# Last down products of a two-layer trunk cut by token thirds, the final norm on token rows, and three dense steps reordered

### Which function is being tuned?

```python
def rms_norm(x, g):
    xf = x.astype(jnp.float32)
    y = xf * lax.rsqrt(jnp.mean(xf * xf, axis=-1, keepdims=True) + RMS_EPS)
    return (y * g.astype(jnp.float32)).astype(x.dtype)

def conv_ffn(h, prev, w_a, w_b, conv_w, conv_b, w_down):
    a = h @ w_a
    g = h @ w_b
    a_ext = jnp.concatenate([prev.astype(a.dtype), a], axis=1)
    T = a.shape[1]
    conv = conv_b + sum(conv_w[j] * a_ext[:, j:j + T] for j in range(CONV_WIDTH))
    y = (jax.nn.gelu(conv) * g) @ w_down
    return y, a_ext[:, -(CONV_WIDTH - 1):]

# in decoder_trunk, for each layer
        x = x + o.reshape(B, T, D_MODEL) @ w_o[i]
        h = rms_norm(x, norm_ffn[i])
        ...
        x = x + y
    return (rms_norm(x, norm_final), ...)
```

### Which lines change?

The last down products of layer 1 are no longer made tile by tile over all tokens. The tokens are cut into 384, 384 and 264; for each third the 8 output tiles are made, one PSUM bank per product, with 6 banks in turn for the first six and 4 after that. DVE adds each to its columns of `xT`. When a third is complete, PE turns its three token blocks between the products of the next third; ACT squares a turned block from PSUM with a row sum and takes the root; DVE takes the reciprocal and multiplies the block by it and by the gain, held as a row on all partitions (a new DMA), into a row buffer of its own; SP stores it. The two old stages are gone. The first products of both layers' last down products that need only the ready half of the activations move ahead of the wait for the other half. In the first chunk of `ffn`, the `rows` transpose of half 0 moves behind b of half 0. In `project_qkv`, POOL's `w.low(1)` waits until the squares are summed up.

```diff
-                        w.low(pool, 1)
-                        pool.wait_ge(x.s_tot, KT - 1)
+                    pool.wait_ge(x.s_tot, KT - 1)
+                    w.low(pool, 1)
+                    if forget:
                         nc.gpsimd.memset(one[:, :], 1.0).then_inc(f_clear, 1)
-                    for s in range(2 if forget else 1, SLABS):
+                    for s in range(2, SLABS):
...
+        Y_TURNED, Y_SCALED = (0, 3, 6), (2, 5, 7)
...
+            CHUNK = 3 * P
+                y_sets = [psum[:, b:b + 2, :].rearrange("p b n -> p (b n)") for b in (6, 4, 0)]
+                def y_set(i):
+                    return y_sets[2 if i == ST else i % 2]
+                def sum_bank(j):
+                    return j % 6 if j < 6 else (j - 6) % 4
...
+                    if not more:
+                        sp.wait_ge(s_lo, 3 * END + 3)
+                        sp.dma_start(gain_row[:, :], row(norm_final).partition_broadcast(P)).then_inc(s_gain, 16)
+                        for i in range(ST + 1):
+                            n, tokens = y_rows(i)
+                            sp.wait_ge(s_y, i + 1)
+                            sp.dma_start(y_prompt[0, tokens, :] if i < ST else y_sample[:, 0, :], yrow[i][0:n, :]).then_inc(s_yout, 16)
...
+                            nc.scalar.activation(junk[0:n, :], y_set(i)[0:n, :], ACT.Square, accum_out=ystat[0:n, i, 0:1]).then_inc(s_ss, 1)
+                            act.wait_ge(s_ss, i + 1)
+                            nc.scalar.activation(ystat[0:n, i, 1:2], ystat[0:n, i, 0:1], ACT.Sqrt, scale=1.0 / D, bias=eps[0:n, :])\
+                                .then_inc(s_std, 1)
...
+                        for c in range(3):
+                            for t in range(KT):
+                                add_columns(c, t)
+                                if c >= 1 and t in Y_SCALED:
+                                    i = 3 * (c - 1) + Y_SCALED.index(t)
+                                    invert_root(i)
+                                    scale_rows(i)
+                        for i in range(6, ST + 1):
+                            invert_root(i)
+                            scale_rows(i)
...
+                    def last_down_products():
+                        pe.wait_ge(s_lo, number_down(END, True) + 1)
+                        pe.wait_ge(s_alo, 2 * END + 1)
+                        for t in range(2):
+                            pe.wait_ge(*((s_acopy, 2 * END + 2) if t == 0 else (s_gated, 2 * END + 2)))
+                            for part in range(3):
+                                down_part(t, 0, part)
+                        pe.wait_ge(s_ahi, 2 * END + 2)
+                        for t in range(2):
+                            for part in (0, 2):
+                                down_part(t, 1, part)
+                        pe.wait_ge(s_alo, 2 * END + 2)
+                        for t in range(2):
+                            down_part(t, 1, 1).then_inc(s_down, 1)
+                        for t in range(2, KT):
+                            pe.wait_ge(s_added, KT * END + t - 1)
+                            split_product(acc[t % 2], down_hi, down_lo, slice(t * P, (t + 1) * P), ACT_PARTS, 2).then_inc(s_down, 1)
...
+                    def turn_rows(i):
+                        n, tokens = y_rows(i)
+                        pe.wait_ge(s_added, KT * END + KT * (i // 3 + 1))
+                        if i >= 2:
+                            pe.wait_ge(s_y, i - 1 if i < ST else 0 + ST - 2)
+                        for t in range(KT):
+                            last = nc.tensor.transpose(y_set(i)[0:n, t * P:(t + 1) * P], xT[:, t, tokens], ident[:, :])
+                        last.then_inc(s_turn, 1)
...
+                    def final_products():
...
+                        for t in range(6):
+                            if t % 3 == 0:
+                                pe.wait_ge(*((s_acopy, 2 * END + 2) if t == 0 else (s_gated, 2 * END + 2)))
+                            for part in range(3):
+                                column_part(0, t, 0, part)
+                        pe.wait_ge(s_ahi, 2 * END + 2)
...
+                        for c in range(3):
+                            for t in range(6 if c == 0 else 0, KT):
+                                pe.wait_ge(s_added, KT * END + last_user(c * KT + t) + 1)
+                                for k in range(2):
+                                    for part in (0, 2, 1):
+                                        last = column_part(c, t, k, part)
+                                last.then_inc(s_down, 1)
+                                if c >= 1 and t in Y_TURNED:
+                                    turn_rows(3 * (c - 1) + Y_TURNED.index(t))
+                        for i in range(6, ST + 1):
+                            turn_rows(i)
...
-                        rows(i, 0, first)
+                            rows(i, 0, first)
                         pe.wait_ge(s_lo, 2 if first else 3 * i + 2)
                         if first:
                             pe.wait_ge(x.s_var, 1)
                         split_product(acc[1], w_hi[1], w_lo[1], slice(0, P), X_PARTS, KT).then_inc(s_b, 1)
+                        if first:
+                            rows(i, 0, first)
...
-                    down_products(END, True)
+                    if more:
+                        last_down_products()
+                    else:
+                        final_products()
...
-        norm_final_rows()
-        store_y()
```

More of the change, by code:

```diff
@@ L917, in _, with add_columns, invert_root, scale_rows @@
                     over_chunks(dve, body)
-                    for t in range(KT):
-                        add_down(END, t, t % 2)
[L920 to L924, removed]
+                    if not more:
+                        nc.vector.memset(eps[:, :], RMS_EPS).then_inc(s_gain, 16)
+                        def add_columns(c, t):
+                            j = c * KT + t
+                            a, b = chunks[c]
+                            dve.wait_ge(s_down, KT * END + j + 1)
+                            nc.vector.tensor_tensor(xT[:, t, a:b], psum[:, sum_bank(j), 0:b - a], xT[:, t, a:b], ALU.add)\
+                                .then_inc(s_added, 1)
+                        def invert_root(i):
+                            n, _ = y_rows(i)
+                            dve.wait_ge(s_std, i + 1)
+                            nc.vector.reciprocal(ystat[0:n, i, 2:3], ystat[0:n, i, 1:2]).then_inc(s_inv, 1)
+                        def scale_rows(i):
+                            n, _ = y_rows(i)
+                            dve.wait_ge(s_inv, i + 1)
+                            if i == 0:
+                                dve.wait_ge(s_gain, 32)
+                            nc.vector.scalar_tensor_tensor(out=yrow[i][0:n, :], in0=y_set(i)[0:n, :], scalar=ystat[0:n, i, 2:3],
+                                                           in1=gain_row[0:n, :], op0=ALU.mult, op1=ALU.mult).then_inc(s_y, 1)
+                        for c in range(3):
[8 more added lines that the diff above has]
+                            scale_rows(i)
@@ L925, in _ @@
+                    for t in range(KT if more else 0):
+                        add_down(END, t, t % 2)
+                        if t >= 1:
+                            nxt.dve_low(dve, t - 1)
+                        if 4 <= t < 7:
+                            nxt.dve_sum(dve, t - 3)
                     if more:
@@ new lines, in down_part, with column_part @@
+                    def down_part(t, k, part):
+                        w, r = ((down_hi, act_hi), (down_hi, act_lo), (down_lo, act_hi))[part]
+                        for c in range(CG):
+                            last = nc.tensor.matmul(acc[t % 2][:, c, 0:NG], w[:, k, t * P:(t + 1) * P], r[:, k, c * NG:(c + 1) * NG],
+                                                    start=(k == 0 and part == 0), stop=(k == 1 and part == 1))
+                        return last
+                    def column_part(c, t, k, part):
+                        w, r = ((down_hi, act_hi), (down_hi, act_lo), (down_lo, act_hi))[part]
+                        a, b = chunks[c]
+                        return nc.tensor.matmul(psum[:, sum_bank(c * KT + t), 0:b - a], w[:, k, t * P:(t + 1) * P], r[:, k, a:b],
+                                                start=(k == 0 and part == 0), stop=(k == 1 and part == 1))
@@ L975, in _ @@
                     over_chunks(pe, body)
-                    down_products(END, True)
+                    if more:
+                        last_down_products()
+                    else:
+                        final_products()
             return nxt, dict(acc=((s_added, KT * CHUNKS - 1), (s_added, KT * CHUNKS)), scratch=(s_down, KT * CHUNKS))
[L981 to L1017, removed]
-                        nc.vector.scalar_tensor_tensor(out=xT[:, k, :], in0=xT[:, k, :], scalar=gain[:, k, 4:5],
```

(1 more changed line is left out.)

82 lines of the change are left out of this document (40 added, 42 removed).

### Where does the old version spend its time?

The page is one execution under the profiler, slowest core; times in us unless marked ns, Lnnn a source line. Parts: engine busy times, 40 slices in busy tenths (PEclk is TensorE's granted clock), DMA queues, the critical chain, the costliest instruction groups (busy, mean ns, idle before and its releaser), DMA issues. The chain is left out here.

```text
span 2999.2 us, 49605 instructions
## 1 busy us (share of the span) xinstructions
PE 2737.8 (91%) x18934; PEld 2549.4 (85%) x18934; DVE 1438.2 (48%) x2053; ACT 927.1 (31%) x1385; POOL 999.2 (33%) x579
## 2 busy tenths in 40 slices
PE   6979978799999999999898888887999999999994
PEld 5976656599999999999797766666999999999993
DVE  6147778744434334333623555775443433334336
ACT  3038766532211111111311555444221111121211
POOL 2226657522232322222211545564132222222220
PEclk9989989999999999999899999898999999999997
DMA  2113304321111111111111333243111111111101
GB/s 103 57 48 98 91 20 117 97 70 30 56 42 56 43 55 42 42 42 43 48 55 44 96 103 89 73 145 94 43 43 57 42 42 42 42 42 55 43 29 57
DMA packets 177556, 182.69 MB, mean 61 GB/s; under 512 B 31927, under 2 KB 167569, under 8 KB 177334
## 3 DMA queue, kind: packets, MB, share of 16 engines
q1 hardware_dynamic: 175086, 172.14, 18.6%
q10 hardware_dynamic: 2304, 8.39, 0.9%
HBM read 171.67 MB, written 8.99 MB: 60 GB/s over the span
## 5 line engine op out<-in xcount | busy, mean ns | idle before, releaser
L334 PE MATMUL psum<-x_hi,w_hi 128*128 128x344 f32 x2688 | 579.4, 324 | 4.2 <-issue 2.7
L334 PE MATMUL psum<-x_lo,w_hi 128*128 128x344 f32 x2688 | 572.8, 321 | 0.0
L334 PE MATMUL psum<-x_hi,w_lo 128*128 128x344 f32 x2688 | 570.6, 321 | 0.0
L334 PEld LDWEIGHTS psum<-x_hi,w_hi 128*128 128x128 f32 x2688 | 453.2, 189 | 7.0 <-issue 4.2
L334 PEld LDWEIGHTS psum<-x_lo,w_hi 128*128 128x128 f32 x2688 | 456.9, 190 | 0.0
L334 PEld LDWEIGHTS psum<-x_hi,w_lo 128*128 128x128 f32 x2688 | 451.0, 189 | 0.0
L867 DVE TENSOR_TENSOR xT<-psum,xT 128x1032 f32<-128x1032 f32 x176 | 216.9, 1232 | 286.7 <-PE psum L334 286.7
L854 POOL TENSOR_TENSOR act_lo<-gate,act_hi 128x1032 fp32r<-128x1032 f32 x44 | 106.2, 2413 | 716.9 <-ACT act_hi L825 716.9
L713 POOL TENSOR_TENSOR w_lo<-raw,w_hi 128x2048 fp32r<-128x2048 f32 x44 | 203.3, 4621 | 421.7 <-ACT w_hi L709 421.7
L1771 POOL TENSOR_SCALAR rows<-rows,stat 128x128 f32<-128x128 f32 (+7 forms) x128 | 219.7, 1725 | 236.5 <-DVE stat L1478 235.9
L875 DVE TENSOR_TENSOR a_pad<-psum,rstd 128x1032 f32<-128x1032 f32 x44 | 54.3, 1233 | 385.3 <-PE psum L334 385.3
(11 more groups left out here) (216 smaller groups left out, 4180.6 us busy)
## 6 DMA issues: line engine op xcount, KB each, us to landing
kpage<-in_cache_k_dram SPq DMA_DIRECT2D x256, 128.0 KB, 2.1
vpage<-in_cache_v_dram SPq DMA_DIRECT2D x256, 128.0 KB, 2.1
raw<-in_ffn_w_a_dram SPq DMA_DIRECT2D x22, 1024.0 KB, 5.1
raw<-in_ffn_w_b_dram SPq DMA_DIRECT2D x22, 1024.0 KB, 5.2
raw<-in_ffn_w_down_dram SPq DMA_DIRECT2D x22, 1024.0 KB, 4.9
raw<-in_w_qkv_dram SPq DMA_DIRECT2D x10, 1024.0 KB, 5.0
ncum<-ncum_scratch ACTq DMA_DIRECT2D x16, 512.0 KB, 3.9
raw<-in_w_o_dram SPq DMA_DIRECT2D x6, 1024.0 KB, 4.9
```

What stands on the lines that cost most here:

```text
L334: last = nc.tensor.matmul(out[:, c, 0:NG], w[:, k, cols], r(k)[:, c * NG:(c + 1) * NG], start=(k == 0 and part == 0), stop=(k == kt - 1 an ...
```

### How long did it take before?

| | us |
|---|---|
| median of 3 runs | 2994.78 (2993.74 to 3006.15) |
| the profiled execution: time | 3000.88 |
| its span on the core | 2999.2 |
| mean granted TensorE clock, as a share of 2.4 GHz | 0.961 |
| PE busy | 2737.8 (91%) |
| DVE busy | 1438.2 (48%) |
| POOL busy | 999.2 (33%) |
| ACT busy | 927.1 (31%) |

### What did the forecast say?

PE, busy 91% of the span, was taken as the bound, so gains come from its pauses and the tail without products. 47.8 + 15.3 + 14.2 + 2.3 = 79.6 us off the 2994.78 median gave 2915, range 2906 to 2932.

### What happened to the run time?

Change in run time: -2.5%.

The changed kernel takes 2921.89 us (median of 4 runs, 2919.79 to 2922.68); the kernel before, run beside it, takes 2995.69 (4 runs, 2993.74 to 3006.15). The ratio is 0.9747, with an interval of 0.9734 to 0.9761: faster by 2.5%. The profiled execution after takes 2921.74, its span is 2920.0 (before: 2999.2), and its mean granted clock is 0.972 (before 0.961).

What follows compares the result with a forecast made beforehand.

Steps and rivals of the forecast that it cites:

- Part A: Last stage of layer 1: early down products and norm by token blocks beside products gain 47.8 us, bounds 44 to 49.5.
- Part B: First `ffn` chunk, both layers: `rows` behind b takes PE's wait off b, gaining 15.3 us, bounds 13 to 15.6.
- Part C: Passage from layer 0 to layer 1: early down products and later `w.low(1)` gain 14.2 us, bounds 11 to 15.
- Part D: Start of the kernel: the same `w.low(1)` move frees the sums of squares, gaining 2.3 us, bounds 1.5 to 2.4.
- 1 (tables): Last stage: alternating square and root reload ACT's tables, 11 us less gain, 2926 us; chance 0.06.
- 2 (lower level in the last stage): Last stage: pauses between thirds and turns drop PE to its lower clock, giving 2933 us; chance 0.08.
- 3 (waits only moved): Parts B, C and D: reorderings only move the waits and give nothing, 2947 us; chance 0.09.
- 4 (a budget of clock): Whole run: PE's clock is granted as a budget, so its mean falls; slower, say 3015 us; chance 0.02.

Runs made afterwards that it cites:

- e8: Kernel after, with token block 7 turned into free PSUM banks so that it no longer waits for block 5's scaling; 2924.67 us, ratio 0.9746.
- e6: The kernel before, file unchanged, run and profiled again for the spread of its stages; 2998.51 us.
- e2: Kernel after, with the `rows` transpose of half 0 put back ahead of product b in the first `ffn` chunk, both layers; 2935.64 us, ratio 0.9782.
- e4: Kernel after, with POOL's `w.low(1)` put back ahead of the sums of squares, in both layers; 2931.96 us, ratio 0.9771.
- e5: Kernel after, plus an unused one-column gelu on ACT before the squares of blocks 1 to 8, forcing two table loads per block; 2936.64 us, ratio 0.978.
- e7: Kernel after, with layer 1's last down products waiting for both halves of the activations before the first one; 2928.31 us, ratio 0.9755.
- e3: Kernel after, with layer 0's last down products waiting for both halves of the activations at their start; 2931.06 us, ratio 0.9759.

### Why was the prediction right, and where it was off?

**The total.** Against the profiled execution the sum gave a span of 2919.6; it was 2920.0. That it came within 0.4 is in part luck: the parts A to D came out 1.7 above the forecast together (D with the 0.4 that isn't the change's), and attention and the other stages that no edit touches took 2.1 of it back. The stated time came out 6.9 below the median measured, and most of that comes from the last step, the subtraction from the median of three runs (2994.78) instead of the profiled 3000.88. In the two later comparisons the kernel before had medians of 3001.32 and 3001.13 (7 runs each), near that profiled time. So the gain by medians depends on the comparison: 73.8 in the result, whose four runs of the kernel before hold those three, and 76.5 for e8, which differs from the kernel after by 0.4; the profiled pair gives 79.2. e6 shows where two executions of one kernel differ (the start and the attention); that the three runs were low for that reason is not shown, since there is no profile of them.

**Part A**, 47.8 forecast, 49.4 measured, inside its bounds. The order of the waits was as described: a pause only for `gate`, PE as the pace in the last two thirds, one table load, no lower level. The size was off in PE's work: the last product ended 26.9 us after `gate`, not 28.6. A turn between products costs 0.9 (as from 2908.22 to 2909.01, 0.79 to 0.85 in the six turns, and 0.09 for the slow first product behind it), not the 1.10 that a turn by itself lasts in the earlier trace rows: 6 x 0.2 = 1.2. A product of 264 columns costs 0.122, near the lower end of my two, not 0.13: 0.4. The 10.0 from there to the end were as forecast: a root took 0.29 instead of 0.19, and fewer handoffs made up for it. (The chain of the earlier trace rows ends 2.2 us before the span does, not 3.4, which is where its last copy begins; the sum used the right 2.25.)

**Part B**, 15.3 forecast, 15.1 measured, and 14.8 when e2 took it back.

**Part C**, 14.2 forecast, 13.35 measured. DVE sets the pace, as said: its last sum ended 34.9 us after `gate` instead of 34.4, since three sums take 3.90 and not 3.7 and the first addition began 0.15 later. The rest came after the sum over squares: 1.37 until the product starts, which the forecast had at 1.3, and 11.6 for the product instead of 11.3.

**Part D**, 2.3 forecast, 3.0 measured, beyond the bound of 2.4. That bound was the pause of one execution. e4, which has the old order, paused 2.84 at the same place: PE's product, relative to DVE's sums, ended half a microsecond sooner there than in the profile of before. In e6 it ended 1.2 sooner, the pause was 3.54, and PE fell to its lower level. A pause that depends on the race of two engines at the start isn't a constant, and the bound should have allowed for it. Counted from the start of DVE's last low part, the variance came 12.8, 12.8 and 14.4 us later in the three profiles of the old order (before, e4, e6) and 9.4 to 10.0 in the seven of the new: D gains between 2.7 and 5.0, and 3.0 is one draw of that.

**Rivals.** 1 (tables): one load in the last stage, and e5 shows what the others would have cost, 11.8 with their gelus. 2 (lower level in the last stage): granted 1.00 from 2880 to 2910, with a pause of 1.23 and turns that change banks between groups of products. The rule of the Trainium skill that spoke for it ("TensorE: Matmul & The Clock Gate", section "A second HAM failure mode: psum-queue depth-cycling") did not show here; e7 shows that a longer pause does bring the lower level. 3 (waits only moved): e2, e3 and e4 each lose what their part had gained. 4 (a budget of clock): the mean rose from 0.961 to 0.972.

**Left open.** Why the attention stages vary by 4 to 6 us between executions was not tried. What still pauses PE in the dense stages is the low part of the first `w_o` slab at the two output projections; it stands in the view of waits of the kernel after (waited for, us in total, times, longest):

```profile
PE psum L335 <- POOL w_lo L384: 18.7, 2, 10.0
```

### What carries over to other kernels?

A tail that works on whole tensors after the last product can be cut along another axis, here tokens, so that all but its last pieces stand beside products; then its length is that of one piece's chain, and the engine with the longest queue per piece has to be checked by its own sum. A sum on VectorE with both inputs in SBUF that met a low part on GpSimd took 5.47 instead of 1.23 us, and with the clock that PE lost behind it the order of the two cost 7.6 in the passage, more than either takes by itself (1.23 and 4.54). Sum the stages of one profiled execution, and give the predicted time against that execution: here a median of three runs lay 6 us below two later medians of seven.

### What did the runs show of the hardware?

- Eight transposes of 128 x 128 last 1.03 to 1.09 us by their rows, but products behind them start 0.79 to 0.85 after their first: between products a turn costs 0.9 in all (after).
- A sum that would take 1.23 us took 5.47 beside a low part of 5.07 on GpSimd, and GpSimd's own, which began during the sum before, took 5.07 instead of 4.54 (e4 against after).
- A product of 264, 344 and 384 columns, each with its own weight load, costs 0.122, 0.157 and 0.175: in proportion to its columns within 2%, at least down to 264 (after).
- After 6.38 us of pause PE made 16 products of 384 columns at 1.2 GHz, in 5.3 us (e7); after 1.23 us none (after). Ahead of the sum over squares at the start, a pause of 2.84 was followed by six matmuls in 2.00 at a granted clock of 1.00 (e4), and one of 3.54 by six in 3.66 at 0.53 (e6).
